# Down weights of the feed-forward part: loaded from the float32 input with conversion, instead of from a bfloat16 copy in DRAM

## The edit

The 11 pieces `wc.22` to `wc.32` and the DRAM tensor `dnb` are gone. The load `dnl` moves from SyncE's queue to GpSimd's, reads the float32 input `wdn` and converts on the way into SBUF. It still waits for `fend`. In GpSimd's list its 11 pieces stand behind `fend`, between the halo steps of the first group. SyncE's wait before the first load of up weights counts 22 pieces instead of 33.

```diff
 pool order:
-... wc.21 ... cr.25 wa.25 wc.22 pa0.48 ... wc.23 ... wc.32 ...
+... wc.21 ... cr.25 wa.25 pa0.48 ...
-fend.0 hl1.0.13 hl2.0.13 hl3.0.13 hl1.0.14 hl2.0.14 hl3.0.14 ...
+fend.0 dnl.0 dnl.1 hl1.0.13 hl2.0.13 hl3.0.13 dnl.2 hl1.0.14 hl2.0.14 hl3.0.14 dnl.3 hl1.0.15 hl2.0.15 hl3.0.15
+dnl.4 ... dnl.5 ... dnl.6 ... dnl.7 ... dnl.8 ... dnl.9 hl1.0.21 hl1.1.0 hl1.1.1 dnl.10 hl1.1.2 ...

-    dnb = nc.dram_tensor("dnb", [NJ, 128, 1024], BF16, kind="Internal").ap()

 pool_engine:
             elif kind == "wc":
-                if s < NJ:
-                    pool.dma_start(out=upb[s], in_=wup[s]).then_inc(s_wc, 16)
-                else:
-                    c = 2 * (s - NJ)
-                    pool.dma_start(out=dnb[c:c + 2], in_=wdn[c:c + 2]).then_inc(s_wc, 16)
+                pool.dma_start(out=upb[s], in_=wup[s]).then_inc(s_wc, 16)
+                continue
+            elif kind == "dnl":
+                if s == 0:
+                    pool.wait_ge(*at("fend", 0))
+                pool.dma_start(out=dnw[:, 2 * s:2 * s + 2, :], in_=wdn[2 * s:2 * s + 2].rearrange("j p n -> p j n")) \
+                    .then_inc(s_dn, 16)
                 continue

 sync_engine:
             elif kind == "upl":
                 if s == 0:
-                    sp.wait_ge(s_wc, 16 * (NJ + 11))
+                    sp.wait_ge(s_wc, 16 * NJ)
...
-            elif kind == "dnl":
-                if s == 0:
-                    sp.wait_ge(*at("fend", 0))
-                sp.dma_start(out=dnw[:, 2 * s:2 * s + 2, :], in_=dnb[2 * s:2 * s + 2].rearrange("j p n -> p j n")) \
-                    .then_inc(s_dn, 16)
```

More of the change, by code:

```diff
@@ L222 @@
 n0a.18 n0b.18 n0a.19 pcar.8 n0b.19 n0a.20 n0b.20 n0a.21 n0b.21 pcar.9 n0a.22 n0b.22 n0a.23 pcar.10 n0b.23 n0a.24
[L223 to L261, removed]
@@ L262 @@
-hl1.1.20 hl2.1.20 hl3.1.20 hl1.1.21 hl2.1.21 hl3.1.21
+n0b.24 n0a.25 n0b.25 frl.3 pcar.11 n0a.26 n0b.26 n0a.27 n0b.27 pcar.12 n0a.28 n0b.28 n0a.29 n0b.29 n0a.30 pcar.13
+n0b.30 pcar.14 n0a.31 n0b.31 n0a.32 n0b.32 n0a.33 n0b.33 cr.15 n0a.34 n0b.34 wa.15 n0a.35 n0b.35 pm.31.0 pm.31.1
+n0a.36 n0b.36 n0a.37 n0b.37 ra.15 rb.15 pm.32.0 cr.16 pm.32.1 n0a.38 n0a.39 n0b.38 wa.16 vone.0 n0b.39 pa0.31 pb0.31
+pm.33.0 pm.33.1 n1a.31 n1b.31 ra.16 rb.16 wc.0 cr.17 wa.17 pm.34.0 n0a.40 n0b.40 pa0.32 pb0.32 pm.34.1 wc.1 n0a.41
@@ new lines @@
+n0b.41 pa1.31 pb1.31 n1a.32 n1b.32 pm.35.0 pa0.33 pb0.33 wc.2 ra.17 rb.17 n1a.33 n1b.33 pm.35.1 cr.18 wa.18 pa1.32
+pb1.32 wc.3 pa0.34 pb0.34 n1a.34 n1b.34 pm.36.0 pm.36.1 n0a.42 n0b.42 wc.4 n0a.43 n0b.43 pa1.33 pb1.33 pa0.35 pb0.35
+ra.18 rb.18 n1a.35 n1b.35 wc.5 cr.19 pa1.34 pb1.34 pm.37.0 pm.37.1 wa.19 n0a.44 n0b.44 wc.6 pa0.36 pb0.36 n0a.45
+n0b.45 pm.38.0 pm.38.1 n1a.36 n1b.36 pa1.35 pb1.35 wc.7 pa0.37 pb0.37 ra.19 rb.19 n1a.37 n1b.37 cr.20 pa1.36 pb1.36
+wc.8 pm.39.0 pm.39.1 wa.20 pa0.38 pb0.38 n0a.46 n0b.46 n0a.47 n0b.47 wc.9 pm.40.0 n1a.38 n1b.38 pa1.37 pb1.37
@@ new lines @@
+pm.40.1 pa0.39 pb0.39 wc.10 ra.20 rb.20 n1a.39 n1b.39 pa1.38 pb1.38 cr.21 wc.11 wa.21 pa0.40 pb0.40 pm.41.0 pm.41.1
+n1a.40 n1b.40 n0a.48 n0b.48 pa1.39 pb1.39 wc.12 n0a.49 n0b.49 pa0.41 pb0.41 pm.42.0 pm.42.1 n1a.41 n1b.41 wc.13
+ra.21 rb.21 pa1.40 pb1.40 cr.22 wa.22 pa0.42 pb0.42 wc.14 pm.43.0 pm.43.1 n1a.42 n1b.42 pa1.41 pb1.41 pm.44.0
+pm.44.1 n0a.50 n0b.50 n0a.51 n0b.51 wc.15 pa0.43 pb0.43 ra.22 rb.22 n1a.43 n1b.43 pa1.42 pb1.42 wc.16 cr.23 wa.23
+pa0.44 pb0.44 pm.45.0 pm.45.1 n1a.44 n1b.44 wc.17 pm.46.0 pm.46.1 n0a.52 n0b.52 n0a.53 n0b.53 pa1.43 pb1.43 wc.18
@@ new lines @@
+pa0.45 pb0.45 ra.23 pa1.44 rb.23 pb1.44 n1a.45 n1b.45 pm.47.0 pm.47.1 wc.19 cr.24 wa.24 pa0.46 pb0.46 n1a.46 n1b.46
+pm.48.0 wc.20 n0a.54 n0b.54 pm.48.1 n0a.55 n0b.55 pa1.45 pb1.45 pa0.47 pb0.47 wc.21 ra.24 rb.24 n1a.47 n1b.47 pa1.46
+pb1.46 pm.49.0 pm.49.1 cr.25 wa.25 pa0.48 pb0.48 pm.50.0 pm.50.1 n1a.48 n1b.48 n0a.56 n0b.56 n0a.57 n0b.57 pa1.47
+pb1.47 pa0.49 pb0.49 ra.25 rb.25 n1a.49 n1b.49 cr.26 pa1.48 pb1.48 pm.51.0 pm.51.1 wa.26 pa0.50 pb0.50 n1a.50 n1b.50
+pm.52.0 pm.52.1 n0a.58 n0b.58 n0a.59 n0b.59 pa1.49 pb1.49 pa0.51 pb0.51 ra.26 rb.26 n1a.51 n1b.51 cr.27 pa1.50
@@ new lines @@
+pb1.50 pm.53.0 pm.53.1 wa.27 pa0.52 pb0.52 n0a.60 n0b.60 n0a.61 n0b.61 pm.54.0 n1a.52 n1b.52 pa1.51 pb1.51 pm.54.1
+pa0.53 pb0.53 ra.27 rb.27 n1a.53 n1b.53 pa1.52 pb1.52 cr.28 wa.28 pa0.54 pb0.54 pm.55.0 pm.55.1 n1a.54 n1b.54 n0a.62
+n0b.62 pa1.53 pb1.53 n0a.63 n0b.63 pa0.55 pb0.55 pm.56.0 pm.56.1 n1a.55 n1b.55 ra.28 pa1.54 rb.28 pb1.54 cr.29
+pa0.56 pb0.56 pm.57.0 pm.57.1 wa.29 n1a.56 n1b.56 pa1.55 pb1.55 pm.58.0 pm.58.1 pa0.57 pb0.57 n1a.57 n1b.57 ra.29
+rb.29 pa1.56 pb1.56 cr.30 wa.30 pa0.58 pb0.58 pm.59.0 pm.59.1 n1a.58 n1b.58 pa1.57 pb1.57 pm.60.0 pm.60.1 pa0.59
@@ new lines @@
+pb0.59 ra.30 pa1.58 rb.30 pb1.58 n1a.59 n1b.59 pa0.60 pb0.60 cr.31 pm.61.0 wa.31 n1a.60 n1b.60 pm.61.1 pa1.59 pb1.59
+pa0.61 pb0.61 pm.62.0 pm.62.1 pm.63.0 n1a.61 ra.31 n1b.61 rb.31 pm.63.1 pa1.60 n2a.-1 pb1.60 n2b.-1 n2a.0 n2b.0
+pa0.62 pb0.62 n2a.1 hl1.0.0 n2b.1 hl2.0.0 hl1.0.1 hl3.0.0 hl2.0.1 hl1.0.2 hl3.0.1 hl2.0.2 hl1.0.3 hl3.0.2 hl2.0.3
+hl3.0.3 n2a.2 hl1.0.4 n2b.2 hl2.0.4 hl3.0.4 n1a.62 hl1.0.5 n1b.62 hl2.0.5 hl3.0.5 hl1.0.6 hl2.0.6 hl3.0.6 n2a.3
+n2b.3 pa1.61 hl1.0.7 pb1.61 hl2.0.7 hl1.0.8 hl3.0.7 hl2.0.8 hl3.0.8 pa0.63 hl1.0.9 pb0.63 hl2.0.9 hl3.0.9 n1a.63
@@ new lines @@
+n1b.63 pa1.62 pb1.62 hl1.0.10 hl1.0.11 hl2.0.10 hl2.0.11 hl3.0.10 hl3.0.11 pa1.63 pb1.63 hl1.0.12 hl2.0.12 hl3.0.12
+fend.0 dnl.0 dnl.1 hl1.0.13 hl2.0.13 hl3.0.13 dnl.2 hl1.0.14 hl2.0.14 hl3.0.14 dnl.3 hl1.0.15 hl2.0.15 hl3.0.15
+dnl.4 hl1.0.16 hl2.0.16 hl3.0.16 dnl.5 hl1.0.17 hl2.0.17 hl3.0.17 dnl.6 hl1.0.18 hl2.0.18 hl3.0.18 dnl.7 hl1.0.19
+hl2.0.19 hl3.0.19 dnl.8 hl1.0.20 hl2.0.20 hl3.0.20 dnl.9 hl1.0.21 hl1.1.0 hl1.1.1 dnl.10 hl1.1.2 hl1.1.3 hl1.1.4
+hl1.1.5 hl1.1.6 hl1.1.7 hl1.1.8 hl1.1.9 hl1.1.10 hl1.1.11 hl1.1.12 hl1.1.13 hl1.1.14 hl1.1.15 hl2.0.21 hl2.1.0
@@ L263 @@
+hl2.1.1 hl2.1.2 hl2.1.3 hl2.1.4 hl2.1.5 hl2.1.6 hl2.1.7 hl2.1.8 hl2.1.9 hl2.1.10 hl2.1.11 hl2.1.12 hl2.1.13 hl2.1.14
+hl2.1.15 hl1.1.16 hl3.0.21 hl3.1.0 hl3.1.1 hl3.1.2 hl3.1.3 hl3.1.4 hl3.1.5 hl3.1.6 hl3.1.7 hl3.1.8 hl3.1.9 hl3.1.10
+hl3.1.11 hl3.1.12 hl3.1.13 hl3.1.14 hl3.1.15 hl2.1.16 hl1.1.17 hl3.1.16 hl2.1.17 hl3.1.17 hl1.1.18 hl2.1.18 hl3.1.18
+hl1.1.19 hl2.1.19 hl3.1.19 hl1.1.20 hl2.1.20 hl3.1.20 hl1.1.21 hl2.1.21 hl3.1.21
 """,
@@ L477, in build_program @@
     for j in range(11):
-        add(tf + 30 + j * 0.01, "sp", "dnl", j)
+        add(tf + 30 + j * 0.01, "pool", "dnl", j)
     add(tf + 29, "sp", "wbfl", 0)
```

## The program it belongs to

```python
def conv_ffn(h, w_up, conv_w, conv_b, w_down):
    u = h @ w_up                                   # 1024 -> 2 x 2816
    C = u.shape[-1]
    u = lax.conv_general_dilated(                  # causal, width 3, depthwise
        u, conv_w.reshape(CONV_WIDTH, 1, C).astype(u.dtype), window_strides=(1,),
        padding=[(CONV_WIDTH - 1, 0)], dimension_numbers=('NWC', 'WIO', 'NWC'),
        feature_group_count=C) + conv_b
    gate, val = jnp.split(u, 2, axis=-1)
    return (jax.nn.gelu(gate, approximate=True) * val) @ w_down   # 2816 -> 1024
```

## Where the time went without the edit

| | us |
|---|---|
| median of 3 runs | 2038.37 |
| lowest and highest run | 2034.93, 2320.04 |
| the profiled execution's own time | 2041.78 |
| its span on the slowest core | 2040.2 |
| spans of the 8 cores | 2017.0 to 2040.2 |
| TensorE busy on that core | 1882.2 (92%) |
| VectorE busy | 1468.2 (72%) |
| ScalarE busy | 1123.1 (55%) |
| GpSimd busy | 553.7 (27%) |

### Profiler output for the unedited kernel

How to read it: one execution, slowest core, us unless ns; L and a number is a source line. 1 busy time by engine, 2 the same in 40 slices (tenths; PEclk the granted TensorE clock), 3 DMA queues, 4 the chain that set the end, 5 groups by cost and what they waited for, 6 DMA issues and landing times.

```text
span 2040.2 us, 37438 instructions; the slowest of 8 cores (2017.0 to 2040.2 us)
## 1 busy us (share of the span) xinstructions
PE 1882.2 (92%) x11364; PEld 1005.4 (49%) x11364; DVE 1468.2 (72%) x2265; ACT 1123.1 (55%) x1910; POOL 553.7 (27%) x1285
## 2 busy tenths in 40 slices
PE   4888899898998979899988999999999999999998
PEld 2666565455555545555544444444444444444443
DVE  4555767667685757677766878969595978969594
ACT  5885865555655646555554545536363645546361
POOL 2321242333443324333332231212122121212100
PEclk9999999999999999999998999999999999999999
DMA  9758856767766875755376622221303031221201
GB/s 251 186 125 177 227 134 120 135 130 144 141 133 131 140 129 125 141 114 105 78 186 176 228 63 83 63 83 43 103 12 104 32 104 42 73 73 53 93 1 62
DMA packets 246292, 231.73 MB, mean 114 GB/s; under 512 B 201792, under 2 KB 202048, under 8 KB 245568
## 3 DMA queue, kind: packets, MB, share of 16 engines
q1 hardware_dynamic: 240880, 203.65, 39.3%
q0 software_dynamic: 5216, 25.69, 8.3%
HBM read 172.15 MB, written 51.38 MB: 110 GB/s over the span
## 4 chain that ended last, share of the span: by engine, by line
PE 76%; DMA 7%; issue 5%; DVE 4%; ACT 4%; POOL 2%; SPq 1%; DVEq 0%; ACTq 0%; POOLq 0%
PE ps L842 29%; PE ps L853 15%; PE ps L804 12%; PE ps L697 9%; PE ps L726 6%; DMA tT_sb<-hc_sb 2%; DMA tT_sb<-mix_sb 2%; DMA fr_sb<-wfold 1%; DMA X_sb<-xall 1%; ACT L865 1%; ACT P_sb L1017 1%; DMA ktok_sb<-kt_sb 1%; POOL P_sb L1487 1%; POOL sm_sb L1389 1%; POOL sm_sb L1392 1%
## 5 line engine op out<-in xcount | busy, mean ns | idle before, releaser
L842 PE MATMUL ps<-h2T_sb,upw_sb 128*128 128x512 bf16 x2816 | 611.3, 379 | 3.0 <-DVE h2T_sb L1336 1.3
L842 PEld LDWEIGHTS ps<-h2T_sb,upw_sb 128*128 128x128 bf16 x2816 | 274.6, 98 | 332.7 <-issue 3.2
L853 PE MATMUL ps<-dnw_sb,aT_sb 128*128 128x512 bf16 x1408 | 305.2, 379 | 0.0
L1389 POOL TENSOR_SCALAR sm_sb<-sm_sb 128x1 f32<-128x1 f32 x230 | 72.7, 316 | 849.5 <-ACT junk_sb L1091 272.8
L1071 ACT ACTIVATE cb_sb<-ps,vecs_sb 128x512 f32<-128x512 f32 x352 | 254.5, 774 | 31.1 <-PE ps L842 29.4
L1344 DVE SCALAR_TENSOR_TENSOR cb_sb<-ps,vecs_sb,cb_sb 128x511 f32<-128x511 f32 x352 | 246.9, 742 | 21.3 <-ACT uh_sb L1078 10.0
L1354 DVE SCALAR_TENSOR_TENSOR cb_sb<-ps,vecs_sb,cb_sb 128x510 f32<-128x510 f32 x352 | 245.6, 738 | 0.0
L853 PEld LDWEIGHTS ps<-dnw_sb,aT_sb 128*128 128x128 bf16 x1408 | 137.8, 98 | 166.1
L1392 POOL TENSOR_TENSOR sm_sb<-sm_sb 128x1 f32<-128x1 f32 x230 | 152.4, 663 | 35.1 <-POOL sm_sb L1389 8.0
L1084 ACT ACTIVATE cb_sb<-cb_sb 128x512 f32<-128x512 f32 x176 | 110.8, 630 | 71.3 <-DVE cb_sb L1354 70.8
L1091 ACT ACTIVATE junk_sb<-ps 128x1024 bf16<-128x1024 f32 x32 | 32.7, 1023 | 200.3 <-PE ps L853 200.2
(11 more groups left out here) (172 smaller groups left out, 2873.8 us busy)
## 6 DMA issues: line engine op xcount, KB each, us to landing
X_sb<-xall SPq DMA_DIRECT2D x97, 512.0 KB, 5.1
x2d<-X_sb SPq DMA_DIRECT2D x33, 512.0 KB, 3.6
xn_sb<-x2d SPq DMA_DIRECT2D x33, 512.0 KB, 4.8
xr_sb<-x2d SPq DMA_DIRECT2D x32, 512.0 KB, 3.8
out<-xr_sb SPq DMA_DIRECT2D x32, 512.0 KB, 2.6
stg_sb<-wst SPq DMA_DIRECT2D x24, 512.0 KB, 9.3
upb<-wup POOLq DMA_DIRECT2D x22, 512.0 KB, 6.4
upw_sb<-upb SPq DMA_DIRECT2D x22, 512.0 KB, 5.4
```

The costliest lines, as they stand in the source:

```text
L842: ins = mm(u[:, 512 * v:512 * v + 512], upw[:, j, v * 1024 + k * 128:v * 1024 + (k + 1) * 128], h2T[:, k, :], start=k == 0, stop=k == 7)
L853: ins = mm(u[:, n * 512:(n + 1) * 512], aT[:, j, i * 128:(i + 1) * 128], dnw[:, j, n * 512:(n + 1) * 512], start=j == 0, stop=j == NJ - 1)
L1389: return pool.tensor_scalar(out_, in_, scale, eps, ALU.mult, ALU.add)
```

## Forecast, written ahead of the run

The prediction took TensorE to bound the kernel in both places the change touches. From 2038 us it took 5 us for the mixer stretch and 0 for the feed-forward loads and their issues: 2033 us, range 2021 to 2044.

## On the chip

About level: a run takes 0.34% less time than it did.

| | before | after |
|---|---|---|
| median of 22 runs each, us | 2039.57 | 2032.08 |
| ratio of the times, 95% interval | | 0.9966 [0.9954, 0.9978] |
| profiled execution: span of the slowest core, us | 2040.2 | 2031.0 |
| that execution: spans of the 8 cores, us | 2017.0 to 2040.2 | 2015.2 to 2031.0 |

The kernel became faster by 0.34% (0.22 to 0.46%), 6.9 us of 2039.6. In some executions of either kernel the four cores of one die or of both (cores 0 to 3, cores 4 to 7) show a lower granted TensorE clock and a longer time; the ratios leave such executions out, and means said to be of an undisturbed die leave such a die out. A single profiled execution can't show a gain of this size well, since its slowest core differs from run to run (core 1 before, core 2 after).

A forecast was written before the change was run, and what follows sets the result against it.

The forecast's parts named there:

- the 5 us: Mixer stretch, 723 to 923 us: without the 11 conversions TensorE idles less; 5 us won, a bit over half of 8.
- The load in the feed-forward part: Feed-forward stage: new loads from GpSimd, issued from 1141 us, end near 1187 us, 9 us before they are wanted; 0 us.
- The rival: Feed-forward stage: last load lands at 1211 us, first down matmul waits 15 us, no mixer gain; 2053 us, no separate chance.

## Afterwards

### Why the prediction was right, and where its account missed

**The time.** The prediction said 2033 us, 5 us less than before, with a range of 2021 to 2044. Measured were 2032.08, and 6.9 us were won (ratio 0.9966 [0.9954, 0.9978]).

**Where the gain comes from.** The prediction put it in the mixer stage, where the 11 conversions had run, and none in the feed-forward part. That held. GpSimd's 17 copies of the small tile `crt_sb` cut the mixer stage into pieces of equal work, called steps here. The six steps from the 11th copy to the 17th, which hold the conversions, went from 303.9 to 298.0 us (mean of the 8 cores), and the span from the first down matmul to the last was 835.5 us in both kernels.

**The mechanism behind the 5 us missed.** The prediction compared TensorE's idle share in long stretches (12.5% with conversions, 8.4% behind them) and DMA shares, and took a bit over half of the difference as the price of DMA traffic; no row gave that half, and the stretch ahead, with more DMA and less idle time (a DMA share of 0.72 against 0.67, 9.0% idle), spoke against traffic as the price. The stretch did come down, to 7.5% idle on the profiled core, but that stretch ahead, where nothing had changed, rose from 9.0% to 11.5%. And the gain isn't spread as traffic would be. The main cause is one conversion: the second of the 11 was issued within 0.6 us of the DMA transposition of `mix_sb` on every core, and that transposition, which the output projection waits for, took 6.7 to 14.9 us instead of 3.0 to 4.7. The step that holds it, from the 11th copy to the 12th, fell from 49.8 to 45.2 us, 4.6 of the 5.9 us. Moving that single conversion some 12 us later in the kernel before, with nothing else changed, brought the step to 45.9 us and the mean of the cores over the whole kernel from 2029.2 +- 1.0 to 2025.5 +- 1.0 us, where the whole change gave 2024.3 +- 0.8. With all 11 conversions put back into the kernel after, unread, the step took 49.8 us; with that one alone put back 49.5; with the other ten put back 46.3; and with all 11 there but that one issued some 12 us later, 45.5. On the four cores of the undisturbed die alone these are 48.7, 48.5, 47.0 and 45.6 us, so the third stands less clearly apart there. So the size came out near by luck, for a reason that was not the prediction's: the average of a 200 us stretch hid a wait of up to 8 us in a single place. What was in the trace to see it was TensorE's waits in the stretch, in which this transposition led with 7.9 us in one piece.

**What the idle time leaves out.** In that step TensorE's idle time fell by 3.4 us and the step by 4.6 (means of the cores). On the profiled core the clock adds to the wait: behind the 7.9 us of it 16 matmuls ran at a granted 0.70, a mix of the levels 2.4 and 1.2 GHz, and took 5.08 us instead of 3.62. The step's mean clock was 0.960 before and 0.981 after, which would account for the rest. But when the kernel after was run again, it was 0.962 with even less idle time, and the step took 46.0 us; so part of that rest is chance. The Trainium skill (TensorE: Matmul & The Clock Gate, Part 1) says that the engine drops to 1.2 GHz when it has been idle and has to be busy again to return to 2.4; the trace agrees, 0.70 behind the wait and 1.00 from 764.2 us on.

**The load in the feed-forward part: zero, as predicted.** The prediction had the last load of down weights in about 46 us after the first was issued, 9 us before it is needed. It was in after 41.4 us (1132.2 to 1173.6), 13 us before. An issue took 0.74 us of GpSimd instead of the 0.6 estimated from the conversions; 11 of them cost nothing, since TensorE was busy 54.54 of the 55 us.

**The rival fell.** It had the converting loads land one after another, 6.4 us each, the last 70 us after the first issue, and TensorE wait 15 us for it. The loads overlapped: they were issued 3.3 us apart and landed 7 to 17 us after their issue over the cores. No first down matmul waited.

**What stays open.** Why the transposition takes so long is not shown, only when. And on the slowest core, which sets the time, moving the one conversion in the kernel before came to 0.9994 [0.9972, 1.0015] of its time, against 0.9970 [0.9951, 0.9988] of the whole change on the same chip. That is 1.2 us of 6.1, so there the other ten conversions may hold most of the gain; whether they do wasn't resolved. Among the other steps only the one from the 14th copy to the 15th, with the last three conversions in it, changed by more than 0.7 us, from 51.2 to 49.3, and most of that stands on one core, which took 60.2 before.

### What to carry to other kernels

Before you price DMA traffic by a stretch's average, list the engine's longest single waits in it, and see what was issued within a microsecond of the transfer that was waited for. Where a background transfer meets a transfer on the critical path at the same place on every core, moving its issue may buy most of what removing it buys; here it was 3.7 of 4.9 us for the mean of the cores, and unclear for the slowest. Check it on all cores and on a fixed piece of the program between two marks: here a piece of some 50 us, as a mean of 8 cores, told 45 from 50 us with one execution each (the same kernel gave 45.2 and 46.0), where whole times needed some 20 runs.

### What the runs showed of the hardware that was not expected

A conversion in flight slows a transposition little or not at all; one issued at nearly the same moment slows it much. Over the 8 cores of the kernel before, transpositions into `tT_sb` took 3.1 us in the median with no conversion in flight (507 of them) and 3.1 with a conversion of down weights in flight that was issued more than 1 us away (68). With one issued within 0.6 us, ahead of the transposition or behind it, all 16 took 6.7 to 14.9 us. With one issued 0.84 us behind it, 7 of 8 took 3.0 to 3.1 us and one 7.5. With conversions of up weights the median was 3.9 us for those in flight from further away (167), and all 16 within 0.6 us took 6.5 to 8.2 us. But 0.8 us isn't a sharp line: in the kernel before with its second conversion moved, the transposition of `hc_sb` 0.8 us ahead of it took 3.7 to 8.0 us. In the six later kernels the transposition of `mix_sb` discussed above took 5.9 to 15.1 us in all 16 cases with the conversion at its side and 3.0 to 4.2 in all 32 without it.

In the worst case it doesn't look like a lack of bandwidth. These are single microseconds of the profiled core of the kernel before (the last three columns: TensorE clock, DMA share, GB/s; a packet counts, with all its time and bytes, where it begins). Behind them stand the conversion's packets that begin between 751 and 752 us (number, MB, their time as a share of 16 engines) and the time to landing of the transfers issued between 744 and 759 us:

```profile
747.00:748.00 1.00, 1.00 (x10) 0.76 (x8) 0.99 (x1) 0.06 (x1) 0.00 (x0) 1.00 0.69 66
748.00:749.00 1.00, 1.00 (x7) 0.47 (x5) 0.90 (x2) 0.97 (x1) 0.00 (x0) 1.00 0.00 0
...
750.00:751.00 1.00, 1.00 (x6) 0.39 (x4) 0.91 (x3) 0.00 (x0) 0.00 (x0) 1.00 0.02 4
751.00:752.00 1.00, 0.24 (x2) 0.00 (x0) 0.58 (x1) 0.00 (x0) 0.00 (x0) 1.00 5.13 460
752.00:753.00 1.00, 0.00 (x0) 0.00 (x0) 0.64 (x1) 0.26 (x1) 0.00 (x0) 1.00 0.14 6
...
757.00:758.00 1.00, 0.00 (x0) 0.00 (x0) 0.00 (x0) 0.00 (x0) 0.00 (x0) 0.50 0.56 229
```

```profile
q0 software_dynamic: 12, 0.36, 391.3%
```

```profile
dnb<-wdn POOLq DMA_DIRECT2D x1, 512.0 KB, 14.4
X_sb<-xall SPq DMA_DIRECT2D x1, 512.0 KB, 13.4
x2d<-X_sb SPq DMA_DIRECT2D x1, 512.0 KB, 11.4
tT_sb<-mix_sb SPq DMA_TRANSPOSE x1, 14.9
```

Between 748 and 751 us hardly a packet begins. Of the time that is counted at 751 us, 5.13 times all engines, 3.91 belong to 12 packets of the conversion, 5.2 us each, where the mean over all packets of that queue is 0.52 us (8.3% of 16 times 2040.2 us, for 5216 packets). All four transfers are late, not only the transposition: over the whole kernel the medians are 5.1 us for loads of `X_sb` and 3.6 for stores to `x2d`. The Trainium skill (DMA: Bandwidth & Descriptors, Queues, rings and completion order) has each DMA engine take packets in turn from the queues that have work. By that alone, as an estimate, the two would share the engines, and the transposition would be late by about the conversion's own time at most, 5.3 to 5.8 us for the third conversion, which met nothing. On five cores it was late by 3.7 to 6.1 us (over 3.0), which sharing could make. On the other three it was late by 7.3, 9.5 and 11.9 us, so there something else holds it too, and no run here tells what.

Nor does such a meeting always cost time: the sixth conversion met a transposition of `mix_sb` in the same way on all 8 cores (7.3 to 9.5 us), and the step that holds it, from the 13th copy of `crt_sb` to the 14th, took 57.5 us before and 57.2 after.
